# Down-projection weights of a mixture-of-experts block loaded from GpSimd's DMA queue

**Profile.** One profiled execution on the slowest core, in us unless ns is written; L12 is line 12 of the kernel. 1 busy time (PEld: TensorE's weight loads), 2 busy tenths in 40 slices (PEclk: granted clock), 3 DMA queues, 4 the chain that ended last, 5 costly groups with the idle time before them and its releaser, 6 DMA issues.

```text
span 1330.2 us, 18716 instructions
## 1 busy us (share of the span) xinstructions
PE 1222.9 (92%) x6953; PEld 554.1 (42%) x6954; DVE 401.3 (30%) x794; ACT 195.9 (15%) x307; POOL 107.7 (8%) x67
## 2 busy tenths in 40 slices
PE   6587669997999999999999999999999999999996
PEld 4465447843343333433333433333333333343332
DVE  4869992644121112211111211111211111221113
ACT  2121013121111111111111111111111111111001
POOL 0716500511000000000000000000000000000001
PEclk9788889996999999999999999999999999999998
DMA  9424223736939999999989999999999979999992
GB/s 273 158 66 131 64 96 105 303 139 252 372 152 392 414 414 414 414 414 415 375 328 414 416 416 415 415 414 414 414 414 414 414 294 415 414 414 417 414 416 85
DMA packets 117301, 436.42 MB, mean 328 GB/s; under 512 B 17712, under 2 KB 34160, under 8 KB 96704
## 3 DMA queue, kind: packets, MB, share of 16 engines
q1 hardware_dynamic: 117280, 436.14, 83.3%
HBM read 432.72 MB, written 1.05 MB: 326 GB/s over the span
## 4 chain that ended last, share of the span: by engine, by line
PE 62%; DVE 13%; DMA 12%; SPq 11%; issue 2%; ACT 1%; DVEq 0%; ACTq 0%
PE ps L1388 24%; PE ps L1397 14%; DMA ring<-in_w_gate_up 11%; PE ps L1359 8%; SPq L447 5%; SPq L437 3%; PE ps L1350 3%; PE ps L1166 3%; PE ps L1265 2%; SPq L440 2%; PE ps L1410 2%; PE ps L1311 2%; DVE rF L911 2%; PE ps L1277 1%; PE ps L1424 1%
## 5 line engine op out<-in xcount | busy, mean ns | idle before, releaser
L1388 PE MATMUL ps<-ring,rD 128*64 128x512 f32 x1808 | 406.3, 598 | 19.7 <-DMA ring<-in_w_gate_up 19.7
L1397 PE MATMUL ps<-ring,rD 128*64 128x512 f32 x1120 | 248.0, 595 | 0.0
L1388 PEld LDWEIGHTS ps<-ring,rD 128*64 128x64 f32 x1808 | 125.0, 137 | 290.5 <-issue 229.6
L1101 DVE TENSOR_SCALAR rD<-ps 128x512 f32<-128x512 f32 x35 | 24.2, 692 | 424.4 <-PE ps L1388 424.4
L1397 PEld LDWEIGHTS ps<-ring,rD 128*64 128x64 f32 x1120 | 77.3, 137 | 141.8 <-issue 140.0
L1359 PE MATMUL ps<-rD,rE 128*128 128x512 f32 x288 | 133.2, 605 | 0.7 <-ACT rD L722 0.7
L1030 DVE CAST rE<-rE 128x64 bf16 (+1 forms) x72 | 10.7, 192 | 328.5 <-PE ps L1388 328.4
L1166 PE MATMUL ps<-ring 128*128 128x256 f32 (+1 forms) x448 | 104.2, 392 | 0.6 <-issue 0.6
L716 ACT ACTIVATE rD<-rD 128x512 f32<-128x512 f32 x35 | 22.0, 629 | 517.0 <-DVE rD L1101 517.0
L1166 PEld LDWEIGHTS ps<-ring 128*128 128x128 f32 x448 | 86.1, 194 | 17.2 <-issue 1.6
L581 POOL TENSOR_TENSOR ring<-rX,rF 128x1024 f32<-128x1024 f32 x2 | 4.7, 2358 | 1010.5 <-DVEq L1127 1010.5
(11 more groups left out here) (320 smaller groups left out, 935.7 us busy)
## 6 DMA issues: line engine op xcount, KB each, us to landing
ring<-in_w_gate_up SPq DMA_DIRECT2D x160, 1024.0 KB, 17.1
ring<-in_w_down SPq DMA_DIRECT2D x256, 512.0 KB, 16.6
ring<-in_w_gate_up SPq DMA_DIRECT2D x96, 512.0 KB, 15.1
ring<-in_w_in SPq DMA_DIRECT2D x14, 1024.0 KB, 8.3
rC<-in_w_gate_up SPq DMA_DIRECT2D x16, 512.0 KB, 15.5
rF<-in_w_gate_up SPq DMA_DIRECT2D x16, 512.0 KB, 15.0
rU<-in_w_gate_up SPq DMA_DIRECT2D x16, 512.0 KB, 15.1
rQ<-in_w_gate_up SPq DMA_DIRECT2D x16, 512.0 KB, 15.2
```

What stands on the lines that cost most here:

```text
L1388: ins = nc.tensor.matmul(ps[64 * h:64 * h + 64, a, :], xT[:, k, :], gsl[odd][k][a][:, h, :], start=False, stop=(k == KT - 1), skip_group_c ...
L1397: ins = nc.tensor.matmul(ps[64 * h:64 * h + 64, 2, :], actT[:, k % 4, 64 * (k // 4):64 * (k // 4) + 64], dsl[odd][k][:, h, :], start=(k == ...
```

**Starting point.**

| what | before |
|---|---|
| median of 3 runs (lowest to highest) | 1328.86 us (1328.78 to 1331.26) |
| span of the profiled execution | 1330.2 us |
| TensorE matmul busy | 1222.9 us (92%) |
| VectorE / ScalarE / GpSimd busy | 401.3 / 195.9 / 107.7 us |
| HBM read, mean over the span | 432.72 MB, 326 GB/s |
| DMA queues with data | q1 hardware_dynamic: 117280 packets, 436.14 MB |
| chain that ended last | PE 62%, DVE 13%, DMA 12%, SPq 11% |

**Task.**

```python
def _moe(h, router_w, router_b, w_gate_up, b_gate_up, w_down, b_down):
    ...
    top_val, top_idx = lax.top_k(logits, TOP_K)
    ...
    for e in range(N_EXPERTS):
        gu = hf @ w_gate_up[e] + b_gate_up[e]
        g, lin = gu[:, :D_EXPERT], gu[:, D_EXPERT:]
        g = jnp.minimum(g, SWIGLU_LIMIT)
        lin = jnp.clip(lin, -SWIGLU_LIMIT, SWIGLU_LIMIT)
        act = g * jax.nn.sigmoid(SWIGLU_ALPHA * g) * (lin + 1.0)
        out = out + combine[:, e:e + 1] * (act @ w_down[e] + b_down[e])
```

**Modification.** The down loads leave SP's program and stand in GpSimd's. The loads for expert 0 come after GpSimd's bias arithmetic, those for expert 1 after `wo_mm` and `parts` (in SP's program, four of them stood ahead of the wait for `parts`), and a loop of its own on GpSimd issues those for experts 2 to 31, each chunk on `dn_done`. Buffers, transfer sizes, the semaphores and all other engines' programs are as before; in SP's program the gate_up loads now follow one another.

```diff
@@ SP
             sp.wait_ge(conv_mm, MT)
-            for k in range(KT):
-                first_dn(0, k)
...
-            sp.wait_ge(wo_mm, 2 * ST)
-            for k in range(4):
-                first_dn(1, k)
-            sp.wait_ge(parts, ST)
-            for k in range(4, KT):
-                first_dn(1, k)
...
                     load_gu(2 * j + odd + 1, 1 - odd, AHEAD, KT, last)
-                    load_dn(2 * j + odd + 2, odd, last)
                     load_gu(2 * j + odd + 2, odd, 0, AHEAD, last)
             last = used_by(EXP - 4)
             load_gu(EXP - 3, 1, AHEAD, KT, last)
-            load_dn(EXP - 2, 0, last)
             load_gu(EXP - 2, 0, 0, AHEAD, last)
             last = used_by(EXP - 3)
             load_gu(EXP - 2, 0, AHEAD, KT, last)
             load_gu(EXP - 1, 1, 0, AHEAD, last)
             load_gu(EXP - 1, 1, AHEAD, KT, used_by(EXP - 2))
-            load_dn(EXP - 1, 1, last)
@@ GpSimd
+            def first_dn(e, k):
+                pool.dma_start(dsl[e][k], T["w_down"][0, e, k * P:(k + 1) * P, :].rearrange("p (a b) -> p a b", b=512)
+                               ).then_inc(dn_in[e][k], 16)
+
+            pool.wait_ge(conv_mm, MT)
+            for k in range(KT):
+                first_dn(0, k)
...
+            pool.wait_ge(wo_mm, 2 * ST)
+            pool.wait_ge(parts, ST)
+            for k in range(KT):
+                first_dn(1, k)
+
+            pool.wait_ge(plan, 1)
+
+            def load_dn(e, odd, last):
+
+                for k in range(KT):
+                    pool.wait_ge(dn_done, last * KT + (k + 1))
+                    pool.dma_start(dsl[odd][k], T["w_down"][0, bass.ds(e, 1), k * P:(k + 1) * P, :].rearrange(
+                        "o p (a b) -> p (o a) b", b=512)).then_inc(dn_in[odd][k], 16)
+
+            with pool.Fori(0, EXP // 2 - 1) as j:
+                for odd in range(2):
+                    load_dn(2 * j + odd + 2, odd, pool.value_load(blk_last[0:1, bass.ds(2 * j + odd, 1)], min_val=0,
+                                                                  max_val=NBLK - 1))
```

More of the change, by code:

```diff
@@ L349, in first_gu @@
                     sp.dma_start(gwhole[k], rows.rearrange("p (a b) -> p a b", b=512)).then_inc(gu_in[e][k], 16)
-            def first_dn(e, k):
-                sp.dma_start(dsl[e][k], T["w_down"][0, e, k * P:(k + 1) * P, :].rearrange("p (a b) -> p a b", b=512)
-                             ).then_inc(dn_in[e][k], 16)
             sp.dma_start(xin[0:META, 2, :], T["meta_tokens"]).then_inc(x_in[2], 16)
@@ L400, in _ @@
                          ).then_inc(late_in, 16)
-            sp.wait_ge(conv_mm, MT)
-            for k in range(KT):
-                first_dn(0, k)
             for n in range(N_IN + 8, N_LOADS):
@@ L441, in load_gu @@
                                      ).then_inc(gu_in[odd][k], 16)
[L443 to L448, removed]
             with sp.Fori(0, EXP // 2 - 2) as j:
```

**Effect.** Run time went up by 1.2%.

The kernel with the change takes 1345.12 us (median of 4 runs, 1344.42 to 1345.71), the kernel before 1328.82 us beside it (1327.31 to 1331.26): ratio 1.0116, 95% interval 1.0100 to 1.0132. It is 16.3 us slower. The spans of the two profiled executions differ by a little less, 1343.5 - 1330.2 = 13.3 us, because the profiled execution of before is the one at 1331.26 us.

A forecast was written before the change was run, and what follows sets the result against it. The prediction took DMA transfers as the limit over most of the expert phase, at 415 GB/s. It summed 1329 + 6 (end) + 6 (extra block near 1064 us) = 1341 us, with 1324 to 1358 us in 8 cases of 10.

The forecast's parts named there:

- the order of arrival: Expert phase: no byte moves away, only arrival order changes; down weights now share the engines with more urgent gate_up loads.
- Saturated transfers: Expert phase, 698 to 1030 us at 415 GB/s: a saturated stretch takes as long as before.
- The share that gets ahead: About 60% of one expert's 4.19 MB of down weights land ahead of the gate_up chunk TensorE awaits: 6 us.
- The sum: Whole kernel: 1329 us plus 6 at the end plus 6 ahead of the extra block near 1064 us: 1341 us.
- The other side: Transfers: two queues keep engines fuller, or gate_up chunks 0 to 2 shorten idle time; about 1320 us; faster: chance 0.25.
- The start: Start of the kernel: counted as zero change.

**Why the prediction was right, and where its sizes came from.**

All five kernels move the same bytes, at 415 GB/s when saturated; they differ in how long no byte moves. That idle time is L x (1 - G / 415), with L the length of a window in us and G its GB/s. It falls around two extra blocks (second blocks of 64 tokens of one expert, which need no new weights) and into the last 40 us:

| kernel | median us | idle at 1st and 2nd stretch, last 40 us | sum | against before: idle, span |
|---|---|---|---|---|
| before | 1328.82 (beside the last three rows: 1329.07) | 10.0, 9.7, 26.6 | 46.3 | |
| the change | 1345.12 | 14.4, 14.2, 31.9 | 60.5 | +14.2, +13.3 |
| change, each expert's down loads held until the last gate_up chunk of the expert ahead of it has landed | 1328.46 | 7.9, 8.5, 28.0 | 44.4 | -1.9, -4.5 |
| before, all loads in SP's queue, but down ahead of one gate_up chunk | 1370.31 | 23.0, 22.4, 37.5 | 82.9 | +36.6, +37.4 |
| change, only expert 31's down loads held | 1342.47 | 14.9, 14.4, 28.2 | 57.5 | +11.2, +8.5 |

The sums follow the spans within 3 us; what fills the rest isn't known.

**Main cause: the order of arrival.** In the changed kernel down weights that are needed a block later land ahead of the gate_up weights for which TensorE waits now. With these down loads still on GpSimd's queue, but held until that gate_up chunk had landed, the kernel took 1328.46 us instead of 1345.12 us. And with no second queue at all, the kernel before with down put ahead of one gate_up chunk in SP's queue took 1370.31 us instead of 1329.07 us.

**Saturated transfers: right.** That a saturated stretch takes as long as before held: 415 GB/s in both, although TensorE idled for some 20 of the 355 us looked at with the change. A late gate_up chunk costs nothing while the transfers stay busy. It costs where TensorE's lateness can't be made good: around an extra block all buffers are full sooner after TensorE gets there, and the transfers stand still for longer (13.7 against 8.1 us at the second); at the end TensorE's last work starts later.

**The share that gets ahead: right.** The estimate was that about 60% of an expert's down weights, worth 6 us, land ahead of the gate_up chunk on which TensorE waits. Counted by packets it was 56% and 57% of the 4.19 MB at the extra blocks and 61% at the end. The Trainium skill, "DMA: Bandwidth & Descriptors", section "Queues, rings and completion order", says that each DMA engine takes turns between the queues that have work, packet by packet. The trace agrees in kind: between 1266 and 1286 us, with loads waiting in both queues, 623 data packets from GpSimd's queue ended and 773 from SP's, where a single queue had served the gate_up chunks first.

**The sum: near in total, with one place missed.** The prediction was 6 us at the extra block near 1064 us and 6 us at the end, 1341 us. There were three places: 4.4 us at an extra block near 660 us, which it left out, 4.5 us at that near 1064 us, and 5.3 us at the end. At the extra blocks the loss itself was 5.6 us each, as estimated: the standstill at the second grew from 8.1 to 13.7 us. Against it stands a gain of some 1.2 us that the prediction had only as its other side: gate_up chunks 0 to 2 no longer stand behind the wait for down, and the gap after the extra block fell from 1.7 to 0.5 us. With down held back as well, the two stretches had 7.9 and 8.5 us of idle time, against 10.0 and 9.7 us before. So the place left out and the gain left out of the sum partly cancel: three places of 6 us would have given 1347 us, and 1345.12 us was measured.

**The other side: borne out only in that small gain.** The prediction's way to a faster kernel was that two queues keep the engines fuller, or that gate_up chunks 0 to 2 shorten the idle time. Two queues moved no more than one: 415 GB/s with either. The Trainium skill, same page, section "Issuing engines are not separate DMA queues", says that transfers run on the same 16 engines whoever issues them, and that more issuers save only issue time. The trace agrees: the rate stayed the same, SP's issuing went from 11% of the chain that ended last to 0%, and nothing was gained by it.

**The start: as counted, zero.** The start of the kernel was taken to lose nothing. The gate_up of one of the first blocks begins at 405.82 us before and at 406.00 us after.

**What to carry to other kernels.**

A single queue is also a priority order: where transfers are the limit, moving one stream to a queue of its own gives it a share at once, even if its data are needed last. Before splitting, ask which bytes the limiting engine waits for next, and hold the less urgent stream back with a wait on the landing of the urgent one. Here that brought the time back to 1328.46 us but gained nothing over one queue (1329.07 us). Look for the cost at places where transfers fall idle (buffers full, the end), since a saturated stretch doesn't show it.

**What the runs showed of the hardware that was not expected.**

Packets from GpSimd's software queue cost the DMA engines the same as those from SP's queue: a packet of 4 KB took 161 ns in the median from the one and 160 ns from the other, in the trace of the change. GpSimd was busy for 530 ns with each transfer of 512 KB. And SP's issuing, which had been 11% of the chain before (its last eight down loads took 13.35 us to issue), was off the chain, with nothing gained.
